# A convolution's second channel group as ScalarE products added up by DMAs, and K and Q rotated by VectorE

**Profiler page.** How to read it: one execution, slowest core, us unless ns; L and a number is a source line. 1 busy time by engine, 2 the same in 40 slices (tenths; PEclk the granted TensorE clock), 3 DMA queues, 4 the chain that set the end, 5 groups by cost and what they waited for, 6 DMA issues and landing times.

```text
span 2427.2 us, 38967 instructions
## 1 busy us (share of the span) xinstructions
PE 2272.7 (94%) x15618; PEld 1923.5 (79%) x15618; DVE 1219.1 (50%) x2924; ACT 559.7 (23%) x1208; POOL 641.5 (26%) x566
## 2 busy tenths in 40 slices
PE   7899999679899799999999999999999999999992
PEld 5434444345545799999999999999999999999992
DVE  5499999895633544533433333333334334343333
ACT  4268811156511111111111111111111111111112
POOL 0003649600000132332332323233223232232310
PEclk9899999789999799999999999999999999999996
DMA  6110100000142798899989889889888798786843
GB/s 182 36 35 1 70 0 0 2 1 1 72 141 78 271 379 298 319 311 319 321 290 313 312 286 314 307 280 311 293 301 311 257 322 281 275 314 237 294 140 148
DMA packets 229822, 511.10 MB, mean 211 GB/s; under 512 B 34720, under 2 KB 39200, under 8 KB 229600
## 3 DMA queue, kind: packets, MB, share of 16 engines
q1 hardware_dynamic: 207888, 449.07, 53.3%
q0 software_dynamic: 21744, 59.40, 6.9%
HBM read 474.48 MB, written 33.95 MB: 209 GB/s over the span
## 4 chain that ended last, share of the span: by engine, by line
PE 72%; DVE 6%; issue 1%; ACT 1%; SPq 0%; DVEq 0%; DMA 0%; ACTq 0%
PE ps L901 41%; PE ps L909 21%; PE ps L831 2%; PE ps L822 2%; DVE arena L1898 2%; PE ps L1613 1%; PE ps L1627 1%; PE ps L865 1%; PE ps L1640 1%; DVE arena L1935 1%; PE ps L1648 1%; DVE arena L1245 1%; PE ps L811 0%; ACT arena L1461 0%; DVE arena L1948 0%
## 5 line engine op out<-in xcount | busy, mean ns | idle before, releaser
L901 PE MATMUL ps<-arena 128*128 128x128 f32 (+8 forms) x8192 | 1032.4, 288 | 4.0 <-issue 4.0
L901 PEld LDWEIGHTS ps<-arena 128*128 128x128 f32 x8192 | 1015.5, 191 | 9.2 <-issue 4.1
L909 PE MATMUL ps<-arena 128*128 128x128 f32 (+8 forms) x4096 | 508.9, 286 | 0.0
L909 PEld LDWEIGHTS ps<-arena 128*128 128x128 f32 x4096 | 505.9, 191 | 0.0
L668 POOL DMA_INDIRECT h_scratch<-arena x151 | 163.0, 1079 | 827.8 <-DVE arena L1135 797.0
L1144 DVE TENSOR_SCALAR arena<-ps,arena 128x128 f32<-128x128 f32 (+8 forms) x256 | 93.9, 367 | 560.6 <-PE ps L901 560.4
L736 ACT ACTIVATE arena<-arena 128x128 f32<-128x128 f32 (+8 forms) x256 | 82.5, 322 | 957.4 <-DVE arena L1144 957.4
L650 POOL DMA_INDIRECT arena<-xn_scratch,arena x151 | 144.0, 954 | 444.1 <-DVE arena L986 345.8
L1528 PE MATMUL ps<-arena 128*128 128x512 f32 (+1 forms) x640 | 237.6, 529 | 1.2 <-ACT arena L1409 1.2
L1128 DVE STREAM_TRANSPOSE arena<-arena 128x320 f32<-128x320 f32 (+2 forms) x128 | 62.7, 491 | 338.6 <-ACT arena L745 337.9
L1528 PEld LDWEIGHTS ps<-arena 128*128 128x128 f32 x640 | 109.9, 190 | 114.4 <-issue 112.4
(11 more groups left out here) (280 smaller groups left out, 1750.7 us busy)
## 6 DMA issues: line engine op xcount, KB each, us to landing
arena<-in_w_gate_up SPq DMA_DIRECT2D x126, 2048.0 KB, 14.7
arena<-in_w_down SPq DMA_DIRECT2D x32, 4096.0 KB, 15.6
arena<-in_w_in SPq DMA_DIRECT2D x6, 2048.0 KB, 8.2
arena<-in_x SPq DMA_DIRECT2D x16, 512.0 KB, 6.2
xn_scratch<-arena SPq DMA_DIRECT2D x9, 512.0 KB, 2.7
h_scratch<-arena SPq DMA_DIRECT2D x9, 512.0 KB, 3.6
arena<-in_w_out SPq DMA_DIRECT2D x1, 4096.0 KB, 14.1
arena<-in_w_gate_up SPq DMA_DIRECT2D x4, 1024.0 KB, 10.5
```

The costliest lines, as they stand in the source:

```text
L901: last = nc.tensor.matmul(ps[:, j % 3, a * CAP:a * CAP + w], w_gu[j // 4][:, k, a, c:c + P], xgT[:, k, 0:w], start=(k == 0), stop=(k == KD ...
L909: return nc.tensor.matmul(ps[:, 3 + f % 4, 0:w], w_dn[it.down][:, k, P * f:P * f + P], hT[:, k, 0:w], start=(k == 0), stop=(k == FJ - 1))
```

**Old kernel.**

| | before |
|---|---|
| time, median of 3 runs | 2428.36 us (2427.95 to 2430.25) |
| the profiled execution: its time, its span | 2428.88 us, 2427.2 us |
| busy: TensorE, VectorE, ScalarE, GpSimd | 2272.7, 1219.1, 559.7, 641.5 us |
| K and Q projected, first rotation to last projection | 344.9 to 452.9 us |
| the stretch 360 to 400: TensorE, VectorE, GpSimd busy | 40.00, 40.00, 38.08 us |
| first logits of attention | 470.1 us |
| 480 to 500: TensorE, VectorE, ScalarE busy | 14.71, 19.65, 8.62 us, granted clock 0.50 |
| 520 to 540: TensorE, VectorE, ScalarE busy | 15.17, 19.72, 11.11 us, granted clock 0.91 |
| first mean of the convolution (L1648) | 552.0 us |
| one rotation on VectorE (index queries): L286, L288, L290 and L291 | 425, 424, 691 and 692 ns |
| one product on ScalarE (L1379) | 1138 ns |

**Computes.**

```python
hn = rmsnorm(h, norm_mix_g[l])
proj = hn @ w_in[l]
glu_val, glu_gate, q, k, v, qi, ki, wi = jnp.split(proj, cuts, axis=-1)
u = glu_val * jax.nn.sigmoid(glu_gate)
u = causal_depthwise_conv(u, conv_w[l], conv_b[l])      # 31 taps, 512 channels
u = jax.nn.silu(layernorm(u, conv_norm_g[l], conv_norm_b[l]))
q = rope(q.reshape(B, S, N_HEADS, HEAD_DIM), positions)
k = rope(k.reshape(B, S, N_HEADS, HEAD_DIM), positions)
...
a = dsa_attention(q, k, v, qi, ki, wi, positions)       # each query sees its 256 best keys
h = h + jnp.concatenate([u, a], axis=-1) @ w_out[l]
h = h + moe_ffn(rmsnorm(h, norm_ffn_g[l]), ...)
```

**Change tried.** Group 1 of the convolution leaves VectorE. ScalarE makes its 31 products, 16 of them beyond the first while K and Q are rotated, and one per step of attention from there on. Each product after the first is added to the sum by a DMA with accumulation that GpSimd issues; each waits for the one before it, and three buffers hold products. VectorE is left with 62 steps: 4 after the masks, then 4 and 3 in turn behind each rotation of a K or Q tile, then one per step of attention. The rotations are VectorE's, and read PSUM directly.

```diff
-CONV_AHEAD = {False: 0, True: 60}
-CONV_BESIDE = {False: 5, True: 2}
+CONV_FIRST, CONV_PER_ROTATION = {False: 0, True: 4}, {False: (0, 0), True: (4, 3)}
+CONV_BESIDE = {False: 4, True: 1}
...
+            def second_products(already=0):
+                w = convw[:, 1, :]
+                if not already:
+                    act.wait_ge(s_pconv, TAPS - 1)
+                    act.wait_ge(s_mask, NT)
+                    nc.scalar.activation(conv_acc[1], cslot[2][:, 0:SEQ], ACT.Identity, scale=w[:, 0:1],
+                                         bias=convb[:, 1:2]).then_inc(s_cpr2, 1)
+                for k in range(1 + already, TAPS):
+                    if k >= 4:
+                        act.wait_ge(s_dconv, 16 * (k - 3))
+                    nc.scalar.activation(second_prod[k % 3],
+                                         cslot[2][:, k:k + SEQ].rearrange("p (a b) -> p a b", a=2), ACT.Copy,
+                                         scale=w[:, k:k + 1]).then_inc(s_cpr2, 1)
+                    yield
...
-                    else:
-                        if r >= 2:
-                            act.wait_ge(s_rotB, r - 1)
-                        copy_proj(U_V + i, raw[r % 2], ps[:, i % 2, :])
...
+                    next(second_channels, None)
...
+                second_rest = second_products(2 * NT)
...
+                    next(second_rest, None)
...
-                if u >= 2:
+                if u - 2 >= U_V + NT:
+                    pe.wait_ge(s_qkr, u - 1 - U_V - NT)
+                elif u >= 2:
                     pe.wait_ge(s_raw, u - 1)
...
                     if i == STAT + 1:
                         pe.wait_ge(s_pconv, TAPS - 1)
-                        pe.wait_ge(s_conv, (CC - 1) * TAPS)
+                        pe.wait_ge(s_dconv, 16 * (TAPS - 1))
+                        pe.wait_ge(s_conv, (CC - 2) * TAPS)
...
-            for r in range(2 * NT):
-                pool.wait_ge(s_raw, U_V + NT + r + 1)
-                if r:
-                    pool.wait_ge(s_rotB, r)
-                if r >= 2:
-                    pool.wait_ge(s_tp, J_K + r - 1)
-                rotate(nc.gpsimd, link, raw[r % 2], rot[r % 2], r % NT).then_inc(s_rotB, 1)
+            for k in range(1, TAPS):
+                pool.wait_ge(s_cpr2, k + 1)
+                if k >= 2:
+                    pool.wait_ge(s_dconv, 16 * (k - 1))
+                nc.gpsimd.dma_start(conv_acc[1].rearrange("p (a b) -> p a b", a=2), second_prod[k % 3],
+                                    accum_op=ALU.add).then_inc(s_dconv, 16)
...
-                        for c in range(1, CC):
+                        for c in range(2, CC):
...
-                for _ in range(CONV_AHEAD[causal]):
+                for _ in range(CONV_FIRST[causal]):
                     next(conv, None)
+                for r in range(2 * NT):
+                    dve.wait_ge(s_proj, U_V + NT + r + 1)
+                    if r:
+                        dve.wait_ge(s_rotB, r)
+                    if r >= 2:
+                        dve.wait_ge(s_tp, J_K + r - 1)
+                    rotate(V, link, ps[:, r % 2, :], rot[r % 2], r % NT, (s_qkr, r + 1)).then_inc(s_rotB, 1)
+                    for _ in range(CONV_PER_ROTATION[causal][r % 2]):
+                        next(conv, None)
```

More of the change, by code:

```diff
@@ L185, in build @@
         conv_prod = conv_acc[1:]
+        upper_half = at(SC, [NT, 2, 512])[:, :, 1, :]
+        second_prod = [upper_half[:, 2 * b:2 * b + 2, :] for b in range(3)]
         tally_junk = [at(KT + 4096 * b, [SEQ], BF16) for b in range(2)]
@@ L226, in build @@
         s_rotB = sem("qk_rotated")
+        s_qkr = sem("qk_projection_read")
         s_tp = sem("tile_transposed")
@@ L252, in build @@
         s_pconv = sem("first_channels_added")
+        s_cpr2 = sem("second_channels_product")
+        s_dconv = sem("second_channels_added")
         s_mean = sem("conv_mean")
@@ L277, in flat, with rotate @@
             return ps[:, bank:bank + n, :].rearrange("p b n -> p (b n)")
-        def rotate(eng, link, src, dst, t):
+        def rotate(eng, link, src, dst, t, read=None):
             s4 = src.rearrange("p (h a c) -> p h a c", h=HEADS, a=2)
@@ L289, in rotate @@
                                    sin2[:, t:t + 1, HALF_HD:HD].to_broadcast([P, HEADS, HALF_HD]), ALU.mult))
-            link(eng.tensor_tensor(d3, s3, cosb, ALU.mult))
+            ins = eng.tensor_tensor(d3, s3, cosb, ALU.mult)
+            if read is not None:
+                ins.then_inc(read[0], 1)
+                eng.wait_ge(read[0], read[1])
+            else:
+                link(ins)
             return eng.tensor_tensor(dst, dst, swapped, ALU.add)
@@ L1308, in _ @@
             sp.wait_ge(s_mx, NT * HEADS)
+            sp.wait_ge(s_dconv, 16 * (TAPS - 1))
             sp.dma_start(wout, w_out[0].rearrange("(k p) n -> p k n", p=P)).then_inc(s_wout, 16)
@@ L1426, in _ @@
             first_channels = products(first_products)
+            second_channels = second_products()
             act.wait_ge(s_u, 2 * CC)
@@ L1601, in attention @@
                 pe.wait_ge(s_tpv, J_M)
-                pe.wait_ge(s_raw, 5 * NT)
+                pe.wait_ge(s_raw, 3 * NT)
+                pe.wait_ge(s_qkr, 2 * NT)
                 def logits(i):
@@ L1896, in conv_steps @@
                             else:
-                                dve.wait_ge(s_conv, done - (CC - 2))
+                                dve.wait_ge(s_conv, done - (CC - 3))
                                 V.scalar_tensor_tensor(dst, src[:, k:k + SEQ], w[:, k:k + 1], dst, ALU.mult, ALU.add
```

**After the run.** Change in run time: +0.39%.

The kernel became slower: 2439.67 us (median of 5 runs, 2436.07 to 2440.32) against 2428.64 us (5 runs), a ratio of 1.0039, 95% interval 1.0029 to 1.0050. The profiled execution is one of the shorter ones: 2436.30 us, span 2434.5, which is 7.4 us more than the profiled one before.

The account below looks back on a forecast made before the run. TensorE was to pace the projections at 7.3 us a tile, and serial accumulating transfers of 5 us attention. 2428.4 us less 7 us ahead of attention and 5 us in it gave 2416 us, range 2400 to 2437 us.

Parts of the forecast that it names:

- attention begins 7 us earlier: Projection of K and Q: rotations on VectorE, 6.8 us per tile under TensorE's 7.3, let attention begin 7 us earlier, near 463 us.
- its last projection ended 4 us later: Projection of K and Q: the first rotation waits for masks and four convolution steps, holding TensorE up by 4 us.
- Convolution steps: VectorE during the projections: without GpSimd beside them, 1.25 us for each step, against 1848 ns before.
- a transfer takes 5 us: Accumulating transfers in attention: estimated at 5 us each, from a plain 512 KB store landing after 3.6 us.
- step 13 of attention comes 55 us after its start: Attention: ScalarE is three products ahead at most, so step 13 comes no sooner than 11 x 5 = 55 us.
- five steps at 3.9 us follow: End of attention: five more steps at 3.9 us make 75 us to the statistics, against 82 before.
- The sum: Whole kernel: 2428.4 - 7 - 5 = 2416 us, with 7 us gained ahead of attention and 5 us in it.
- The way to the other side: Attention: an accumulating transfer takes 7 us, fourteen need 98 us against 82, kernel about 2438 us; slower overall had 20%.
- The extra product on ScalarE: Attention, rival cause tested afterwards: ScalarE's added product, 1.14 us a step, costs the time by itself; no chance given.
- The low clock of TensorE: Attention, rival cause tested afterwards: TensorE's lower granted clock, 0.68 over the stretch, costs the time; no chance given.

**Why the prediction was wrong.**

**The main cause.** Forecast were 2416 us, a gain of 12; measured were 2439.67, a loss of 11. The kernel became slower because the 30 accumulating transfers of group 1 run strictly one after the other, one in 5.8 us once attention has begun. ScalarE, whose queue is in order, has to wait for them ahead of the copies and exponentials in the first 14 of the 32 steps of attention. No compute engine sets that pace: from 480 to 500 us TensorE, VectorE, ScalarE and GpSimd all stood idle together for 4.9 of 20 us, against 0.1 before. With two chains of transfers side by side, the same products and one addition more to join the sums, the kernel took 2407.62 us instead of 2439.67. With the transfers of the last 14 taps left out, the stretch from the first logits to the first mean fell from 98.5 to 66.5 us; with half the bytes in each transfer it fell to 81.6.

**That attention begins 7 us earlier: right, with 6.2 us.** TensorE stood 2.55 us before the third K tile, as VectorE reached its first rotation late, and took 8.62 us for that tile instead of 6.87; its last projection ended 4 us later than before, as forecast. VectorE's rotation of the last tile was then done soon, and the first logits came at 464.0 us instead of 470.1. Convolution steps took 1278 ns, forecast 1.25 us. The 1848 ns that the prediction took for a step beside GpSimd's rotations is a mean that has 16 steps of 1280 ns from attention in it; beside the rotations it was 2018 ns. With the rotations on VectorE and the convolution kept there as before, the kernel was 4.9 us faster (2423.71 us).

**That a transfer takes 5 us: right for its landing, short for the pace.** The 5 us were an estimate from a plain store that landed after 3.6 us. A transfer landed after 5.0 us, but behind each landing come about 0.5 us before the next is under way, and some took longer; from one issue to the next it was 5.8 us on average.

**That step 13 of attention comes 55 us after its start, by 11 transfers of 5 us: this step failed.** Step 13 is the one at which ScalarE makes the last product of group 1. The mechanism was right, a chain of transfers that sets the pace; its length was mis-sized, in the number of transfers and in the time of each. Measured were 76.5 us, until transfer 27 had landed, for which that last product waits. I took transfers 1 to 16 as landed when attention begins, since 16 products belong to the stage ahead of it. But GpSimd issued one per projected tile of 7.3 us, beginning only after the first tile had been rotated and turned, at 365.5 us; the first logits, at 464.0, found transfer 14 under way since 459.3. So 14 transfers (14 to 27) of 5.8 us, less the 4.7 us gone, stood between there and step 13: 76.5 us. Of the 21.5 us that I was short, about 10.3 are the three transfers more (3 x 5 us, less the 4.7), and 11.2 the pace (14 x 0.8 us).

**That five steps at 3.9 us follow: nearly right.** It was 22.0 us instead of 19.5 until the mean. The forecast had no limit from the end of the chain itself: the last transfer was issued at 551.58 us and landed near 556.6. So by this estimate the mean could not have come before 556.6 us, later than the 552.0 of before, even if ScalarE had never waited.

**The sum.** Forecast were 7 us gained ahead of attention and 5 us in it. Measured were 6.2 us gained and 16.7 us lost (98.5 against 81.9), together 10.5 us more at the mean. The time of the whole grew by 11.0 us between the medians, and by 7.4 us between the two profiled executions. The way to the other side that the prediction named, a chain of transfers slower than the steps it replaced, is what happened, though at 5.8 us a transfer and 17 still to land, and not at 7 us and 14. That both give 98 us for the stage is luck.

**What else could have done it.** The extra product on ScalarE didn't: with all products and no late transfers the stage took 66.5 us; ScalarE is the next limit there, at 18.97 of 20 us. The low clock of TensorE didn't either. The granted clock was 0.50 to 0.75 between 480 and 540 us, where the levels are 0.50 (1.2 GHz) and 1.00 (2.4 GHz), but TensorE was busy for only 7.03 us of the first 20. With the late transfers left out, the clock stood at 1.00 from 500 us on, for the same matmuls.

**What isn't settled.** The runs of the change lie near 2436 and near 2440 us. In the profiled one, from the shorter ones, the experts' first product comes 9.4 us later than before and the last normalisation 6.9 us, so 2.5 us of the shift were made up in between. There is no trace of a longer one, so why that varies is left open.

**What to carry to other kernels.**

Before work goes to a serial chain (transfers that each wait for the last), multiply its whole pace from issue to issue by the number of links that are still open when the stage begins; links of the stage before count as long as they haven't landed. An engine with an in-order queue shouldn't wait for a slow chain ahead of work that others need: make the chain faster, as two chains did here. More buffers would let the engine run further ahead; that wasn't run, and here it could have brought the mean no further forward than the end of the chain near 556.6 us. A sum over DMAs can be split into two sums and joined by one addition at the end; here that cut the time for a tap from 5.8 to 3.0 us, at which the DMA engines were full.

**What the runs showed of the hardware.**

A transfer from SBUF to SBUF that adds kept the DMA engines about twice as long for its bytes as the experts' traffic did. With two under way their share was 1.02 at 174 GB/s over 35 us; weights and activations of the experts moved at 378 GB/s with a share of 1.02 between 860 and 900 us. Pieces of the same size differ alike: a packet of 2048 bytes took 190 ns on average in the adding transfers and 91 ns in the weight loads of that stretch. The weights come from HBM, so how much of the difference is the adding isn't shown; no plain transfer from SBUF to SBUF was run. Here are the two stretches, of the kernel with two chains and of the kernel before.

```profile
470.00:505.00 35.00, 27.72 (x157) 14.91 (x156) 20.16 (x89) 30.05 (x77) 14.40 (x12) 0.68 1.02 174
```

```profile
860.00:900.00 40.00, 40.00 (x350) 39.57 (x349) 16.07 (x44) 5.40 (x15) 15.11 (x15) 1.00 1.02 378
```

Alone, 512 KB landed after 5.0 us and 256 KB after 3.8. A line through both has a fixed part of 2.6 us and 1.2 us for each 256 KB; two points don't test it. Summed over the packets in the traces, one such transfer kept all 16 engines busy for 3.0 us at 512 KB and for 1.8 us at 256 KB. That leaves about 2.0 us of the landing time in both, in which they were not busy with it.

The Trainium skill, page "DMA: Bandwidth & Descriptors", section "Anatomy of one DMA — SWDGE (gpsimd) path", fits a DMA issued by GpSimd with 2.0 us plus its bytes at 436 GB/s; an estimate from that fit is 3.2 us for 512 KB and 2.6 us for 256 KB. The measured 5.0 and 3.8 us of these adding transfers are longer, and they decide; their slope is half as fast as that of the fit.

VectorE's convolution step, which reads two inputs of 128x1024 from SBUF, took 2018 ns beside GpSimd's products and sums, 1280 ns in the same kernel once GpSimd was idle, and 1278 ns in the kernel after, where GpSimd only issued DMAs. The Trainium skill, page "GPSIMD Engine Reference", section "Specifications", lists GpSimd's way to SBUF as shared with VectorE, with contention where VectorE reads two inputs from SBUF; the three numbers agree with that.
